# Ten of eleven low-part subtraction pairs of the second-half gated tiles move from VectorE to GpSimd

### What does this kernel compute?

```python
    h2 = _rmsnorm(x, g_fn)
    gt, up = jnp.split(h2 @ w_fi, 2, axis=-1)
    x = x + (jax.nn.silu(gt) * up) @ w_fo
```

### What was edited?

POOL gets a loop over the in rounds whose tile lies in a group's second half, except the tile of the very last in round. For each it waits for the high parts and the sums, subtracts two blocks of hid_b (128x576) and then three blocks of hid_a (128x864), with the same semaphores as before. DVE no longer does these in the rounds concerned; in the last one (`last_turn`) it still does.

```diff
--- before.py
+++ after.py
@@ -732,6 +732,18 @@
                 pool.tensor_tensor(row(m_lo, j), row(merged, j), row(m_hi, j).bitcast(F32), ALU.subtract)\
                     .then_inc(mlo_ready, 1)
 
+
+            for i in range(NR):
+                if not is_in(i) or place_of(i)[0] != "second" or i + 1 == OUT_AT[LAST_G]:
+                    continue
+                k, n = place_of(i)[2], seconds_before(i)
+                pool.wait_ge(second_hi, n + 1)
+                pool.wait_ge(second_sum, 2 * n + 2)
+                pool.tensor_tensor(hid_b[:, 0:2, 1, k, :], hid_b32[:, 0:2, 1, k, :], hid_b[:, 0:2, 0, k, :].bitcast(F32),
+                                   ALU.subtract).then_inc(second_lo, 1)
+                pool.wait_ge(second_sums_hi, n + 1)
+                pool.tensor_tensor(hid_a[:, 2:5, 1, k, :], hid_a32[:, 2:5, 1, k, :],
+                                   hid_a[:, 2:5, 0, k, :].bitcast(F32), ALU.subtract).then_inc(second_sums_lo, 1)
 
             pool.wait_ge(xfin_ready, KT)
             for b in range(2):
@@ -2263,7 +2275,6 @@
                     gated_tile(i - 1)
                     if place_of(i - 1)[0] == "second":
                         second_tile_sums(i - 1)
-                        second_tile_lo(i - 1)
                     elif not is_held(i - 1):
                         dve.wait_ge(tile_ready, ins_before(i))
                         dve.wait_ge(set_free, i)
@@ -2273,9 +2284,7 @@
                     lo_a22_s4(i)
                 elif i == 0:
                     lo_a22_s4(i)
-                if is_in(i - 1) and place_of(i - 1)[0] == "second" and not last_turn:
-                    second_sums_tile_lo(i - 1)
-                elif is_in(i - 1) and not is_held(i - 1) and not last_turn:
+                if is_in(i - 1) and place_of(i - 1)[0] == "first" and not is_held(i - 1) and not last_turn:
                     first_tile_lo(firsts_before(i - 1), place_of(i - 1)[2])
                 if i < PLAIN:
                     first_tile_lo(i, i)
```

### Where does the old version spend its time?

The page is one execution under the profiler, slowest core; times in us unless marked ns, Lnnn a source line. Parts: engine busy times, 40 slices in busy tenths (PEclk is TensorE's granted clock), DMA queues, the critical chain, the costliest instruction groups (busy, mean ns, idle before and its releaser), DMA issues. The chain is left out here.

```text
span 987.5 us, 18418 instructions
## 1 busy us (share of the span) xinstructions
PE 941.7 (95%) x6830; PEld 914.5 (93%) x6830; DVE 781.7 (79%) x1217; ACT 465.6 (47%) x676; POOL 124.0 (13%) x116
## 2 busy tenths in 40 slices
PE   5999989999999999999999999999999999999792
PEld 5999979999999999999999999988999999999692
DVE  6875889698698869876355579899888999899795
ACT  5633354245244534633733344455445555455462
POOL 4033051014004200600231000000000000000002
PEclk9988999999999999999999999999999999999996
DMA  6226512521531162042332222222223213232112
GB/s 187 86 65 146 90 43 108 203 85 36 183 130 47 53 235 85 22 159 87 118 127 86 85 85 81 93 86 87 86 91 124 76 65 117 97 118 86 43 44 96
DMA packets 25091, 97.26 MB, mean 98 GB/s; under 512 B 6816, under 2 KB 6960, under 8 KB 20672
## 3 DMA queue, kind: packets, MB, share of 16 engines
q1 hardware_dynamic: 23280, 78.01, 24.7%
q0 software_dynamic: 1744, 18.42, 6.0%
HBM read 84.03 MB, written 12.39 MB: 98 GB/s over the span
## 5 line engine op out<-in xcount | busy, mean ns | idle before, releaser
L1168 PE MATMUL ps<-h_hi,w_hi 128*128 128x288 f32 x896 | 195.2, 300 | 0.0
L1168 PE MATMUL ps<-h_lo,w_hi 128*128 128x288 f32 x896 | 192.7, 297 | 0.0
L1168 PE MATMUL ps<-h_hi,w_lo 128*128 128x288 f32 x896 | 192.7, 297 | 0.0
L758 ACT ACTIVATE w_hi<-raw 128x1024 fp32r<-128x1024 f32 x76 | 80.5, 1059 | 188.2 <-PE ps L1168 177.5
L1168 PEld LDWEIGHTS ps<-h_hi,w_hi 128*128 128x128 f32 x896 | 144.5, 190 | 2.0 <-issue 1.3
L1168 PEld LDWEIGHTS ps<-h_hi,w_lo 128*128 128x128 f32 x896 | 145.3, 190 | 0.0
L1168 PEld LDWEIGHTS ps<-h_lo,w_hi 128*128 128x128 f32 x896 | 145.2, 190 | 0.0
L1528 DVE TENSOR_TENSOR w_lo<-raw,w_hi 128x1024 fp32r<-128x1024 f32 x76 | 95.4, 1256 | 59.6 <-ACT w_hi L758 59.4
L1743 DVE SCALAR_TENSOR_TENSOR conv<-a_p,vec,conv x120 | 95.8, 798 | 0.2
L1438 PE MATMUL ps<-cols_b,late 128*128 128x288 f32 x432 | 63.5, 296 | 2.0 <-ACT tmp L1056 2.0
L1438 PE MATMUL ps<-cols_b,main 128*128 128x288 f32 x432 | 62.2, 297 | 3.2 <-ACT hf L1052 2.5
(11 more groups left out here) (325 smaller groups left out, 1891.5 us busy)
## 6 DMA issues: line engine op xcount, KB each, us to landing
raw<-w_head_in SPq DMA_DIRECT2D x40, 512.0 KB, 3.5
raw<-w_fp_in SPq DMA_DIRECT2D x18, 1024.0 KB, 4.8
cs<-st_c_in POOLq DMA_DIRECT2D x4, 2048.0 KB, 9.6
c_s_out<-cs POOLq DMA_DIRECT2D x4, 2048.0 KB, 7.7
raw<-w_fo_in SPq DMA_DIRECT2D x8, 1024.0 KB, 4.9
x<-xT_in SPq DMA_DIRECT2D x16, 288.0 KB, 4.3
raw<-w_cgcv_in SPq DMA_DIRECT2D x8, 512.0 KB, 3.8
raw<-w_ga_in SPq DMA_DIRECT2D x8, 512.0 KB, 3.5
```

The costliest lines, as they stand in the source:

```text
L758: act.activation(w_hi[:, s, :], raw[:, s, :], ACT.Copy).then_inc(hi_ready, 1)
L1168: last = pe.matmul(ps[:, 2 * s + b, 0:HALF], wt[:, w, k * P:k * P + P], src[:, k, b * HALF:b * HALF + HALF], start=(k == 0 and wt is w_hi ...
```

### What were the times without the change?

| | |
|---|---|
| time, median of 3 runs | 992.68 us (990.0 to 995.41) |
| profiled execution, its time | 989.06 us |
| profiled execution, its span | 987.5 us |
| PE busy | 941.7 us (95%) |
| DVE busy | 781.7 us (79%) |
| ACT busy | 465.6 us (47%) |
| POOL busy | 124.0 us (13%) |
| mean granted TensorE clock | 0.984 of full speed |

### Faster or slower?

Slower: a run takes 0.63% more time than it did.

The changed kernel takes 1000.19 us (median of 8 runs, 996.71 to 1005.44). The kernel before took 994.21 us in 8 runs of the same sessions. The ratio is 1.0063, 95% interval 1.0037 to 1.0089: slower by about 6 us (6.3 by the ratio, 6.0 between the medians). The profiled execution has a span of 998.5 us.

The account below looks back on a forecast made before the run. DVE, not PE, was taken to limit rounds gating second-half tiles. Three full rounds of 1.8 us, six of about 1.2 and 0.8 before the output give 13, less perhaps 2 of slack: +11, 1004 us, range 996 to 1010.

Parts of the forecast that it names:

- The hold: DVE operations on SBUF alone wait until POOL's operation ends; DVE gets back 1.82 us and is held for up to 3.5.
- POOL's durations: POOL's two subtractions per tile: 1.40 us for 128x576 and 2.10 for 864 columns by proportion, 3.5 us together.
- First group: Rounds also finishing a first-half tile: 1.54 us idle + 2.10 held - 1.82 saved = +1.8 us a round.
- some slack to come off: Slack of rounds next to the output ones takes perhaps 2 us back from the 13 us sum.
- Later groups: Rounds without a first-half tile: 3.5 us less some 0.45 of PSUM reads less 1.82, +1.2 to +1.4 each.
- What the saving would be without the hold: If only DVE's 1.82 us a tile counted: DVE about 11 us a round, PE sets the pace, some 8 us go.

### Why was the prediction right, and what it over-counted?

**The outcome and its cause.** Slower was forecast, and slower it is: ratio 1.0063 (1.0037 to 1.0089), 1000.19 us, inside the range of 996 to 1010. The loss is about 6 us, where 11 us were forecast. The main cause is that while POOL runs an operation on SBUF, DVE operations with both inputs in SBUF are held until about its end. With POOL's two operations cut to 4 columns a block, the same waits and signals, and the output products reading zeros in place of the missing low parts, the kernel took 985.53 us instead of some 1000, and DVE's busy time fell from 785.0 to 764.0 us with the same operations. With the kernel before and, in addition, POOL subtracting 1440 columns a tile in a buffer of its own, it took 1012.73 us instead of 993.38. Offloading 18.2 us of DVE work (ten tiles at 1.82) made other DVE operations longer by more, so that DVE's busy time went from 781.7 to 785.0 us.

**The hold, step by step.** The prediction read it from one operation of an earlier stage, 1.58 us instead of 1.22 under POOL. The changed kernel shows the same: a 128x576 subtraction, 0.75 us alone, takes 2.63 us when issued just behind POOL's five-block half of 2.04 us, and ends 0.62 us after it. It works both ways: POOL's 1.43 us operation takes 2.3 us when it meets a running DVE operation. An operation with one input in PSUM took 0.46 us under POOL, its usual time (0.45). By the Trainium skill, "SBUF — State Buffer", section "Who interferes with whom", a DVE instruction with two SBUF inputs contends with a GpSimd instruction that reads SBUF, and one with at most one SBUF input outside the two-port modes does not. The traces agree with both halves of it: 0.75 us became 2.63, and 0.45 stayed at 0.46.

**POOL's durations.** 1.40 and, by proportion, 2.10 us were forecast; alone they are 1.43 and 2.04. Right.

**First group.** The prediction gave 1.8 us to each of three rounds and 0.8 to the fourth, 6.2 us, with some slack to come off. The rounds grew from 13.02 to 14.5 us, 1.5 each after 1.6 in the first; then the next round, which had no first-half tile, gave 1.8 back and the output rounds took 2.0 again. The sum is +4.8 us. The mechanism was the one forecast: DVE waits 1.56 us for ACT's high part of the first-half tile, POOL's first operation runs under that wait, and POOL's second holds the operation behind it. The size was over by about a quarter: the hold behind POOL's second operation was put at 2.10 us and measured 1.88 (0.75 became 2.63), and the group's last two rounds together cost 0.2 us, not 0.8.

**Later groups: the step that missed.** 1.2 us for each of six rounds, 7.2 us, was forecast, from the full 3.5 us of POOL's work less a PSUM read. Measured are +0.9 us for the second group and +2.0 for the third, 2.9 in all. The 3.5 us are not all a hold. In most later rounds DVE's next sum is issued about 0.2 us ahead of POOL, so POOL waits and not DVE; in the first of each group it is issued 0.3 us behind POOL and is held for 1.0 us. One DVE operation gets in between POOL's two. What is left in the two later rounds that were followed is 2.4 and 2.5 us of hold against 1.82 us saved; how much of it falls in slack was not measured. Rounds inside these groups became 0.5 to 0.6 us shorter or 0.2 to 0.5 longer; the loss sits in the last rounds ahead of the outputs: in the last in round of all, a weight subtraction that PE waits for took 2.85 us instead of 1.23, and with the hold ahead of it PE started 2.2 us later, counted from the combining. The kernel after, then the kernel before:

```profile
922.96 2.85 DVE L2048 TENSOR_TENSOR main<-main,main 128x1024 fp32r<-128x1024 f32 x1
...
925.87 1.85 PE L1450 MATMUL ps<-hid_a,main 128*128 128x288 f32 x12 [2.80 <-DVE main L2048]
```

```profile
914.35 1.23 DVE L2036 TENSOR_TENSOR main<-main,main 128x1024 fp32r<-128x1024 f32 x1 [0.16 <-ACT main L1019]
...
915.63 1.85 PE L1438 MATMUL ps<-hid_a,main 128*128 128x288 f32 x12 [2.37 <-DVE main L2036]
```

**What the saving would be without the hold.** Forecast: rounds of some 11 us and 8 us in all. The kernel with POOL's operations cut short gained 7.8 us by the medians (985.53 against 993.38; the ratio of 0.9911 says about 9), so the sum was near, but by another way. In the first group the rounds fell only from 13.02 to 12.62 us, because ACT's high part came next as the limit, and the whole group gave 1.7 us; the second group gave 2.3 us with its output rounds, and the third 3.2 us up to its last in round.

**What stays open.** With only the six later tiles on POOL the kernel was slower by 0.40% and 0.54% in two measurements, with only the first four by 0.61%; the halves do not add up to the whole's 0.63%. In the traces they nearly do up to the last in round (+1.4 or +0.1 and +5.1, against +4.8; the 1.4 and the 5.1 hold 1.4 and 0.8 us of a weight transfer that landed late, by chance of the execution). In that round PE waits 2.4 to 2.8 and then 4.3 us, and behind these waits the granted clock of a stretch lay anywhere from 1.00, the 2.4 GHz level, to 0.53, near the 1.2 GHz level. Twelve products behind the shorter wait took from 1.85 to 3.25 us. The slow products added from 0.6 us (the change, beside 2.2 us of hold) to 3.8 us. How slow they are varied between two executions of one kernel (29.0 and 27.6 us for the round), so its share in the medians is not settled, nor whether a kernel's timing favours it. The one profile of the kernel before was a favourable one: behind the 4.3 us wait its first twelve products took 0.7 us less than in any of the seven others.

### What carries over to other kernels?

An idle POOL is not a free engine for DVE's two-input SBUF work: it took 3.5 us for what DVE did in 1.82, and held DVE for 1.9 to 2.5 us. Before moving such work, look in the trace of the kernel at hand for a DVE operation issued under a POOL operation, and compare its length with its usual one; then price the move by what DVE issues while POOL runs (PSUM operands pass), not by POOL's idle share. If the work must go there, POOL's operations belong under DVE's waits or its PSUM reads (no run here tried to place them so), and check what limits the stage next, here ACT's high part, before counting the saving in full.

### What did the runs show of the hardware?

- Back to back, the two engines alternate: under three POOL operations in a row (4.79 us in all) DVE got one operation through after each, and each waited for one of POOL's. Cutting the work into more operations did not spare DVE: 1440 columns in three parts held it for 2.1 us in a first-group round, where 576 and 864 columns in two parts held it for 1.9 us.
- The hold needs no shared tile: POOL worked in a buffer that no other engine touched.
- A short idle time of PE can be followed by a slow stretch that costs about as much again, and not in every execution. After waits of 2.8 us the same two groups of twelve products took 1.85 and 1.75 us in one execution and 3.25 and 3.08 in another, 2.7 us more, with a granted clock of 0.59 in that stretch. After the wait of 4.3 us the clock was low in all eight profiles (0.66 in the kernel before, 0.57 in the change).
- The same weight transfer landed up to 1.4 us later in some executions than in others: ACT waited for it 1.13 us in the kernel before, and 1.13 and then 2.43 us in two profiles of the changed kernel.
